# All products with the high part of a weight unit before those with its low part

**Trace summary.** How to read it: one execution, slowest core, us unless ns; L and a number is a source line. 1 busy time by engine, 2 the same in 40 slices (tenths; PEclk the granted TensorE clock), 3 DMA queues, 4 the chain that set the end, 5 groups by cost and what they waited for, 6 DMA issues and landing times.

```text
span 967.2 us, 11749 instructions
## 1 busy us (share of the span) xinstructions
PE 956.6 (99%) x4635; PEld 787.6 (81%) x4635; DVE 746.4 (77%) x775; ACT 553.8 (57%) x592; POOL 43.3 (4%) x61
## 2 busy tenths in 40 slices
PE   7999999999999999999999999999999999999998
PEld 6878888888888888888888888888888888888886
DVE  4978879899865777879999785963565678799985
ACT  6556655656655755656565655555344465565662
POOL 3511000000000000000000021000000000000000
PEclk9999999999999999999999999999999999999999
DMA  8733966562364434966472265445435459556521
GB/s 299 260 127 124 357 227 217 165 227 87 130 227 144 157 105 131 323 224 245 145 260 89 91 235 186 164 149 199 153 127 199 161 182 345 182 176 215 178 84 44
DMA packets 112487, 177.48 MB, mean 183 GB/s; under 512 B 6824, under 2 KB 74544, under 8 KB 112432
## 3 DMA queue, kind: packets, MB, share of 16 engines
q1 hardware_dynamic: 110992, 172.73, 53.1%
q0 software_dynamic: 1280, 3.94, 1.2%
q10 hardware_dynamic: 160, 0.07, 0.0%
HBM read 175.66 MB, written 1.05 MB: 183 GB/s over the span
## 4 chain that ended last, share of the span: by engine, by line
PE 91%; DVE 5%; ACT 1%; issue 1%; DMA 1%; POOL 0%; SPq 0%; DVEq 0%; ACTq 0%
PE psum L1830 28%; PE psum L1832 28%; PE psum L1831 27%; PE psum L1902 4%; DVE low L1216 2%; DVE arena L1617 1%; DVE arena L1401 1%; PE psum L2240 1%; DVE small L1616 1%; PE psum L1919 1%; PE psum L2271 1%; DMA raw<-in_ev_w_in 1%; ACT arena L818 1%; PE psum L1943 0%; DVE arena L1610 0%
## 5 line engine op out<-in xcount | busy, mean ns | idle before, releaser
L1216 DVE TENSOR_TENSOR low<-raw,high 128x2048 fp32r<-128x2048 f32 (+1 forms) x123 | 277.3, 2258 | 100.4 <-ACT high L746 100.1
L1830 PE MATMUL psum<-high,xh 128*128 128x512 f32 x732 | 291.2, 398 | 1.5 <-DVE low L1229 1.5
L1832 PE MATMUL psum<-high,xl 128*128 128x512 f32 x732 | 285.7, 390 | 0.0
L1831 PE MATMUL psum<-low,xh 128*128 128x512 f32 x732 | 285.2, 390 | 0.0
L746 ACT ACTIVATE high<-raw 128x2048 fp32r<-128x2048 f32 (+1 forms) x125 | 236.4, 1891 | 61.6 <-PE psum L1832 60.4
L1830 PEld LDWEIGHTS psum<-high,xh 128*128 128x128 f32 x732 | 137.5, 188 | 30.1 <-DVE low L1229 1.7
L1222 DVE TENSOR_TENSOR low<-arena,high 128x2048 fp32r<-128x2048 f32 x63 | 144.1, 2288 | 22.9 <-ACT high L751 22.9
L1832 PEld LDWEIGHTS psum<-high,xl 128*128 128x128 f32 x732 | 137.4, 188 | 29.5
L1831 PEld LDWEIGHTS psum<-low,xh 128*128 128x128 f32 x732 | 137.6, 188 | 26.8
L751 ACT ACTIVATE high<-arena 128x2048 fp32r<-128x2048 f32 x63 | 120.6, 1914 | 40.2 <-PE psum L1832 39.9
L1830 PE MATMUL psum<-high,gh 128*128 128x512 f32 x264 | 103.9, 394 | 0.6 <-DVE gl L1355 0.5
(11 more groups left out here) (187 smaller groups left out, 878.1 us busy)
## 6 DMA issues: line engine op xcount, KB each, us to landing
raw<-in_ffn_w SPq DMA_DIRECT2D x84, 512.0 KB, 4.9
raw<-in_w_in SPq DMA_DIRECT2D x52, 512.0 KB, 4.6
arena<-in_ffn_w SPq DMA_DIRECT2D x48, 512.0 KB, 6.4
raw<-in_od_w_qkv SPq DMA_DIRECT2D x24, 512.0 KB, 4.8
raw<-in_w_ffn_down SPq DMA_DIRECT2D x22, 512.0 KB, 4.5
raw<-in_ev_w_in SPq DMA_DIRECT2D x12, 512.0 KB, 5.8
arena<-in_w_ffn_gate SPq DMA_DIRECT2D x12, 512.0 KB, 6.0
arena<-in_w_ffn_up SPq DMA_DIRECT2D x12, 512.0 KB, 6.9
```

What stands on the lines that cost most here:

```text
L1216: nc.vector.tensor_tensor(low[:, n % RING, 0:cols], raw[:, RING_AT[n] % RING, 0:cols], high[:, n % RING, 0:cols].bitcast(F32), ALU.subtrac ...
L1830: nc.tensor.matmul(out, sh, wh, start=start, stop=False, skip_group_check=True)
L1831: nc.tensor.matmul(out, sh, wl, start=False, stop=False, skip_group_check=True)
L1832: return nc.tensor.matmul(out, sl, wh, start=False, stop=stop, skip_group_check=True)
```

**Starting point.**

| what | value |
|---|---|
| median of three runs | 969.07 us |
| profiled execution | 969.02 us |
| span of its trace | 967.2 us, 11749 instructions |
| TensorE products busy | 956.6 us, 99% |
| VectorE, ScalarE busy | 746.4 us (77%), 553.8 us (57%) |
| granted TensorE clock | full in all 40 slices |
| TensorE's waits | 4.4 us for the first gains, 1.5 us for the first low half, 0.5 us for `gl` (3 times), 0.5 us for ScalarE in the first attention, 0.4 us for `xn` (2 times) |

**Reference program.**

```python
for layer in range(DEPTH):                      # 2 layers
    h = rms_norm(x, norm_mix_g[layer])
    x = x + (even_mixer(h, ...) if layer % 2 == 0 else odd_mixer(h, ...))
    h = rms_norm(x, norm_ffn_g[layer])
    x = x + (silu(h @ w1) * (h @ w3)) @ w2      # w1, w3: 1024 x 2816
# then one layer of the second block: h @ w_in (1024 x 6656), retention, block attention, three output products, ffn
```

**Modification.** In `wide_unit`, in `product` and in those units of `tall_unit` that are not the last of their sum, the products with the high part of the weights (with high and with low tokens) come first, behind a wait for the high part alone; the products with the low part follow, behind the wait for the low part. In the first unit of a pair (`second` is 0) both row blocks run their high products before any low product; in the second unit the first row block is finished first, as `done` is signalled there. `mid` now comes after the first row block's high products, in `product` after all eight of them. The number of products and the signals at the end of a unit are what they were.

```diff
+            def with_high(out, n, k, cols, sh, sl, c0, c1, start):
+                wh = slot_tile(high, n, k, cols)[:, c0:c1]
+                nc.tensor.matmul(out, sh, wh, start=start, stop=False, skip_group_check=True)
+                nc.tensor.matmul(out, sl, wh, start=False, stop=False, skip_group_check=True)
+
+            def with_low(out, n, k, cols, sh, c0, c1, stop):
+                return nc.tensor.matmul(out, sh, slot_tile(low, n, k, cols)[:, c0:c1], start=False, stop=stop, skip_group_check=True)
...
-                for t in range(NT):
+                def high_products(t):
                     for q, v in free:
                         pe.wait_ge(q, v - 1 + t)
                     if bank_free is not None:
                         pe.wait_ge(*bank_free[t])
                     if xk is not None:
                         wait_x(xk, t, second)
+                    if t == 0:
+                        if halved:
+                            pe.wait_ge(first_half_high, HALVED.index(n) + 1)
+                        else:
+                            pe.wait_ge(high_ready, n + 1)
+                    for k in range(4):
+                        kk = 4 * second + k
+                        if halved and t == 0 and k == 2:
+                            pe.wait_ge(high_ready, n + 1)
+                        s = x_tile(kk, t)
+                        with_high(bank(banks[t], 0, cols), n, k, cols, xh[s], xl[s], 0, cols, kk == 0)
+                    if mid and t == 0:
+                        mid()
...
+                high_products(0)
+                if second:
+                    low_products(0)
+                    high_products(1)
+                else:
+                    high_products(1)
+                    low_products(0)
+                low_products(1).then_inc(unit_used, 1)
...
+                if not stop:
+                    order = [(t, k, h) for t in range(NT) for k in range(2) for h in range(2)]
+                    pe.wait_ge(high_ready, n + 1)
+                    for t, k, h in order:
+                        if xk is not None and (k, h) == (0, 0):
+                            wait_x(xk, t, k0 // 4)
+                        s = (slice(None), k0 + k, slice(t * P, (t + 1) * P))
+                        with_high(bank(banks[2 * t + h]), n, k, D, sh[s], sl[s], h * 512, (h + 1) * 512, start and k == 0)
+                        if mid and (t, k, h) == (0, 1, 1):
+                            mid()
+                    pe.wait_ge(low_ready, n + 1)
+                    for t, k, h in order:
+                        s = (slice(None), k0 + k, slice(t * P, (t + 1) * P))
+                        ins = with_low(bank(banks[2 * t + h]), n, k, D, sh[s], h * 512, (h + 1) * 512, False)
+                    ins.then_inc(unit_used, 1)
+                    return
...
                     n = n0 + FFN_AT["P", p, i]
+                    pe.wait_ge(high_ready, n + 1)
+                    for k in range(4):
+                        with_high(out, n, k, 512, *tile(k), 0, 512, start and k == 0)
+                    if mid:
+                        mid()
                     pe.wait_ge(low_ready, n + 1)
                     for k in range(4):
-                        ins = three_products(out, n, k, 512, *tile(k), 0, 512, start and k == 0, stop and k == 3)
-                        if mid and k == 1:
-                            mid()
+                        ins = with_low(out, n, k, 512, tile(k)[0], 0, 512, stop and k == 3)
```

More of the change, by code:

```diff
@@ L1841, in wide_unit, with x_tile @@
                 halved = n in HALVED
[L1842 to L1845, removed]
-                for t in range(NT):
+                def x_tile(kk, t):
+                    return slice(None), kk, slice(t * P, (t + 1) * P)
+                def high_products(t):
                     for q, v in free:
@@ L1852, in wide_unit, with low_products @@
                         wait_x(xk, t, second)
+                    if t == 0:
[11 more added lines that the diff above has]
+                        mid()
+                def low_products(t):
+                    if t == 0:
+                        if halved:
+                            pe.wait_ge(first_half_low, HALVED.index(n) + 1)
+                        else:
+                            pe.wait_ge(low_ready, n + 1)
                     for k in range(4):
@@ L1856, in wide_unit @@
                             pe.wait_ge(low_ready, n + 1)
-                        s = (slice(None), kk, slice(t * P, (t + 1) * P))
-                        ins = three_products(bank(banks[t], 0, cols), n, k, cols, xh[s], xl[s], 0, cols,
-                                             kk == 0, kk == KD - 1)
+                        ins = with_low(bank(banks[t], 0, cols), n, k, cols, xh[x_tile(kk, t)], 0, cols, kk == KD - 1)
                     if second and t == 0:
                         ins.then_inc(done, 1)
-                    if mid and t == 0:
-                        mid()
-                ins.then_inc(unit_used, 1)
+                    return ins
+                high_products(0)
+                if second:
+                    low_products(0)
+                    high_products(1)
+                else:
+                    high_products(1)
+                    low_products(0)
+                low_products(1).then_inc(unit_used, 1)
             def wide(unit, second, cols=512, xk=None, mid=None):
@@ L1879, in tall_unit @@
             def tall_unit(n, sh, sl, k0, banks, start, stop, mid=None, xk=None, late=None):
+                if not stop:
[8 more added lines that the diff above has]
+                            mid()
+                    pe.wait_ge(low_ready, n + 1)
+                    for t, k, h in order:
[3 more added lines that the diff above has]
+                    return
                 pe.wait_ge(low_ready, n + 1)
-                order = [(k, h) for h in range(2) for k in range(2)] if stop else [(k, h) for k in range(2) for h in range(2)]
+                order = [(k, h) for h in range(2) for k in range(2)]
                 for t in range(NT):
@@ L1889, in tall_unit @@
                         ins = three_products(bank(banks[2 * t + h]), n, k, D, sh[s], sl[s], h * 512, (h + 1) * 512,
-                                             start and k == 0, stop and k == 1)
-                        if stop and k == 1 and (t, h) != (1, 1):
+                                             start and k == 0, k == 1)
+                        if k == 1 and (t, h) != (1, 1):
                             ins.then_inc(tall_part, 1)
```

**Estimate beforehand.** The prediction took TensorE to bound the kernel, busy for 956.6 of 967.2 us. It summed 969.1 - 0.9 (start) + 1.2 (six entries of x) = 969.4 us, no change, range 967.3 to 971.6.

**Effect.** Run time stayed within half a per cent, up by 0.18%.

The changed kernel takes 971.09 us (median of 17 runs, 970.57 to 971.75) against 969.52 us for the kernel before in the same job (17 runs, 968.78 to 970.45). The ratio is 1.0018 with a 95% interval of 1.0011 to 1.0024: slower by 1.57 us, clear of the noise but small. The profiled execution took 970.57 us, its span is 968.8 us.

A forecast was written before the change was run, and what follows sets the result against it.

The forecast's parts named there:

- Where a new x enters: At six places the second row block, asked for 0.95 us earlier, waits about 0.2 us for VectorE's low parts: 1.2 us lost.
- The gain at the start: In the first unit, four high products run early and the unit ends near 15.7 instead of 16.65 us: 0.9 us gained.
- the path through the first attention stage should pass this on: After the first unit, the first attention stage was to keep the 0.9 us gained at the start.
- The other mid-unit work has its inputs earlier than that: Mid-unit work away from the six entries of x finds its inputs ready; no waiting was added to the sum for it.
- No cost of the order: Inside the units, the order of the products was taken to carry no TensorE time, so nothing was added for it.
- The even spacing of the products: In TensorE's rows, it shows no time tied to product order, which a win over 0.2% (chance 0.13) would need.
- the added semaphore waits: One more semaphore wait in a unit, which should hide behind the queue; no time was added for it.

**Why the prediction was right or wrong.**

The forecast was 969.4 us with no change likeliest, in a range of 967.3 to 971.6 us. The kernel takes 971.09 us against 969.52 before, slower by 0.16% by the medians. So the time lies inside the range and the change is under 0.2%, but the sum was 1.7 us short. Of these, 0.45 us lie in the time it started from (969.07 us, the median of three runs, against 969.52 of 17); the rest is a slowdown of 1.57 us where 0.3 was added up.

**The main cause.** The loss comes from two shifts of place that the new order brought with it, and not from the order. Where a new x enters, the second row block and the transposes come four products earlier, and TensorE waits for VectorE's low parts of x: 1.60 us at six places. In the last product of a pair the transposes come two products later, and so does what they feed: 1.36 us of waiting at three places. With high products still first, but each row block finished before the next and all transposes back at their old places, the kernel took 969.16 us against 969.37 for the kernel before on the same chip. With only the six entries of a new x put back it took 969.31 us, with only the transposes inside the last pair product put back 969.73 us. Either repair takes back most of the loss, as two gains stand against it: 0.84 us where waits for the normalised x went, and 0.47 us in small steps, of which half is left without a cause.

**Where a new x enters: right, a little small.** The forecast said that the second row block would be asked for 0.95 us earlier and would wait about 0.2 us for VectorE's low parts of x at each of six places, 1.2 us in all. The traces before and after, laid on each other by the count of products, show 0.23 to 0.30 us at each, 1.60 us in all. At the second layer's entry the second block starts 0.67 us after the transposes instead of 0.36.

**The gain at the start: the size was right, that it is kept was wrong.** The first unit was to end 0.9 us earlier, and in the changed kernel's trace it did, by 0.96 us. The forecast then said that the path through the first attention stage should pass this on. That step failed. In the second halved unit TensorE waited 0.49 us for a copy by ScalarE at 19.59 us, as the transposes there had moved up. And the attention stage is timed by VectorE and GpSimd, whose work from 31 to 62 us is the chain that ended last: TensorE waited for VectorE's low part of the pooled tokens until 52.89 us (52.84 before), and its second set of logits started at 64.16 us behind 0.51 us of waiting where it had started at 64.23 behind 0.47. With the first unit alone in the new order the kernel took 969.33 against 969.37 us, no gain at all. What is left of the 0.96 us in the changed kernel's trace is 0.10, and the medians leave about as little.

**"The other mid-unit work has its inputs earlier than that": wrong in one place, by oversight.** This looked only at what would come earlier. Inside a product of a pair the transposes moved the other way, from after 6 products to after 8. They feed ScalarE and VectorE, whose result the next unit needs: TensorE waited 0.45 us more for it at the end of each of the three networks. The other shift, of the transposes in the unit behind it to 0.9 us earlier, removed a wait for the normalised x at two of the three ends, 0.42 us each. The forecast had neither; together they are +0.52 us in the changed kernel.

**No cost of the order: right.** The even spacing of the products was read as no time tied to their order, and the added semaphore waits as hidden. With all places back the kernel ran in the new order and with the added waits without being slower (0.9997, interval 0.9988 to 1.0006). The order even gains a little that the forecast put at nothing: three units that began just as their low part was ready start 0.08 us sooner.

The sum again, with what the traces show: -0.10 instead of -0.9 for the start, +1.60 instead of +1.2 for the entries, +0.52 for the ends of the networks, -0.47 in small steps: +1.55 instead of +0.3 us. The start is the term that failed most. The two terms that were left out nearly cancel, +0.52 against -0.47, and that is luck: either alone is half a microsecond.

**What to carry to other kernels.**

Changing the order inside a unit also moves whatever hangs between its parts; list for every such piece whether it comes earlier (then its input must be there) or later (then what it feeds must still be there in time), and price both from the starts in the timeline. A wait saved early is worth nothing ahead of a stage that another chain of engines times: look for the next place where the fast engine waits, and ask what sets that time. Where the products are the same, lay the two traces on each other by the count of products; a loss of 0.2% then comes apart into steps of tenths of a microsecond that the totals and the lists of waits do not show.

**What the runs showed of the hardware that was not expected.**

The twelve index products ahead of the first unit ran at two paces. In the kernel before, their starts lie 0.11 to 0.12 us apart after the first (128x256 each). In the changed kernel the first seven start 0.21 to 0.27 us apart and the last five 0.11 to 0.12, with one step of 0.17 between, although this part of the program is the same; the timeline of the kernel after:

```profile
8.38 0.41 PE L2149 MATMUL psum<-xh,low 128*68 128x256 f32 x1
8.60 0.41 PE L2150 MATMUL psum<-xl,high 128*68 128x256 f32 x1
8.81 0.41 PE L2148 MATMUL psum<-xh,high 128*68 128x256 f32 x1
...
9.85 0.28 PE L2148 MATMUL psum<-xh,high 128*68 128x256 f32 x1
9.96 0.28 PE L2149 MATMUL psum<-xh,low 128*68 128x256 f32 x1
```

The view of the windows gives a granted clock of 1.00 for this stretch (stretch, us, busy time of each engine, granted clock, DMA share, GB/s):

```profile
7.60:9.60 2.00, 2.00 (x11) 1.75 (x10) 1.25 (x4) 1.76 (x3) 0.00 (x0) 1.00 1.08 329
```

But the trace holds no record of the granted clock for most of it, and the view counts time without a record as full clock, as the page's row of 40 slices does. The first record in the kernel after, at 1.00, begins at 9.55 us, which is where the pace changes; in the kernel before it begins at 7.96 us, and its pace changes there. In the two kernels with only the entries or only the product's place back it begins at 7.69 and 10.66 us. The pace of the slow products is 256 columns in about 0.21 us, 1.2 columns per ns, and of the others 2.2. The Trainium skill, on the page "TensorE: Matmul & The Clock Gate", section "Wait — 56ns, not 53.3ns?", gives N / 1.2 GHz from start to start for the array at its lower clock; an estimate from it for 256 columns is 213 ns, and the trace's 0.21 us agrees. So a granted clock of 1.00 at the head of a kernel needs a look at the starts. The lower clock also delays the first unit of the kernel after: it starts behind the slow index products at 10.19 us, where with only the entries back, at full clock since 7.69 us, it starts at 9.41. Why the change comes at another time in each run was not tried, and what it costs the whole kernel was not measured by itself.
